# Low halves of the score weights moved from Pool to VectorE in the ranking, with shorter norm chains and a reordered start of the values

**Profiler page.** How to read it: one execution, slowest core, us unless ns; L and a number is a source line. 1 busy time by engine, 2 the same in 40 slices (tenths; PEclk the granted TensorE clock), 3 DMA queues, 4 the chain that set the end, 5 groups by cost and what they waited for, 6 DMA issues and landing times.

```text
span 1769.9 us, 24022 instructions
## 1 busy us (share of the span) xinstructions
PE 1687.3 (95%) x8695; PEld 1482.3 (84%) x8695; DVE 1354.5 (77%) x2747; ACT 723.3 (41%) x1121; POOL 655.1 (37%) x376
## 2 busy tenths in 40 slices
PE   4799999999799999889999979999999999999998
PEld 1678877877599999889999979999999988888886
DVE  6546655674369999689999768888877788888897
ACT  3246546543444343344444333333333343333333
POOL 1222312334347574621111135555543454433330
PEclk9899999999899999899999989999999999999999
DMA  9122242433043433456777799999989899999993
GB/s 370 45 106 85 96 177 85 143 119 131 12 139 118 144 125 97 128 182 244 276 282 288 288 378 364 334 356 347 328 294 325 279 336 385 384 386 383 383 384 119
DMA packets 162011, 417.96 MB, mean 236 GB/s; under 512 B 13568, under 2 KB 83200, under 8 KB 156032
## 3 DMA queue, kind: packets, MB, share of 16 engines
q1 hardware_dynamic: 113536, 266.88, 42.4%
q0 software_dynamic: 36864, 134.23, 20.9%
q10 hardware_dynamic: 11520, 15.73, 2.4%
HBM read 373.80 MB, written 42.99 MB: 235 GB/s over the span
## 4 chain that ended last, share of the span: by engine, by line
PE 81%; DVE 13%; DMA 3%; POOL 1%; issue 1%; ACT 1%; SPq 0%; DVEq 0%; ACTq 0%
PE bank L910 30%; PE bank L854 22%; PE bank L658 10%; PE bank L898 5%; PE bank L816 5%; PE bank L833 1%; DMA arena<-w_ada 1%; DVE arena L1513 1%; PE bank L684 1%; PE bank L747 1%; DMA gates<-gates_scratch 1%; DVE slots L1445 1%; PE bank L726 1%; DMA gates_scratch<-stage 1%; DVE idx L1452 1%
## 5 line engine op out<-in xcount | busy, mean ns | idle before, releaser
L854 PE MATMUL bank<-h_split,u_split 128*128 128x384 f32 x3072 | 560.8, 338 | 7.2 <-POOL u_split L560 7.2
L854 PEld LDWEIGHTS bank<-h_split,u_split 128*128 128x128 f32 x3072 | 538.0, 189 | 13.3 <-POOL u_split L560 9.1
L910 PE MATMUL bank<-v_late,a_late 128*128 128x512 f32 x1440 | 326.7, 389 | 0.0
L910 PEld LDWEIGHTS bank<-v_late,a_late 128*128 128x128 f32 x1440 | 270.2, 188 | 56.1
L578 POOL DMA_INDIRECT rows<-eu,idx x128 | 178.7, 1396 | 354.0 <-DVE dots L1434 332.4
L578 POOL DMA_INDIRECT rows<-ev,idx x128 | 179.7, 1404 | 252.7 <-DVE row_sum L1541 226.1
L550 POOL TENSOR_TENSOR block_split<-arena,block_split 128x1024 fp32r<-128x1024 f32 x50 | 122.8, 2460 | 318.1 <-ACT block_split L972 318.1
L1121 ACT ACTIVATE gelus<-bank 128x384 f32<-128x384 f32 x128 | 62.9, 492 | 379.9 <-PE bank L854 379.8
L910 PE MATMUL bank<-v_split,a_split 128*128 128x512 f32 x864 | 207.0, 393 | 9.1 <-DVE a_split L1592 9.1
L910 PEld LDWEIGHTS bank<-v_split,a_split 128*128 128x128 f32 x864 | 162.6, 189 | 41.8 <-issue 9.4
L1541 DVE SCALAR_TENSOR_TENSOR row_sum<-rows,agate,row_sum 128x1024 f32<-128x1024 f32 x127 | 162.6, 1281 | 4.2 <-DVE row_sum L1541 0.5
(11 more groups left out here) (230 smaller groups left out, 2380.9 us busy)
## 6 DMA issues: line engine op xcount, KB each, us to landing
u_raw<-euT SPq DMA_DIRECT2D x128, 512.0 KB
v_raw<-ev SPq DMA_DIRECT2D x128, 512.0 KB
arena<-w_blocks SPq DMA_DIRECT2D x50, 512.0 KB, 9.0
arena<-w_ada SPq DMA_DIRECT2D x12, 2048.0 KB, 8.2
gates_scratch<-stage SPq DMA_DIRECT2D x24, 1024.0 KB
gates<-gates_scratch SPq DMA_DIRECT2D x64, 384.0 KB
gelu_scratch<-gelus ACTq DMA_DIRECT2D x80, 192.0 KB, 3.4
gelus<-gelu_scratch SPq DMA_DIRECT2D x80, 192.0 KB
```

Source lines behind the costliest of these rows:

```text
L854: last = pe.matmul(ps[6 + b][:, 0:TD], us[:, b, wp, k * P:(k + 1) * P], hs[:, xp, k, 0:TD], start=(k == 0 and q == 0), stop=(k == DC - 1 a ...
L910: last = pe.matmul(ps[2 * t + f][:], a[:, ap, t * P:(t + 1) * P], v[:, vp, f * 512:(f + 1) * 512], start=(first and q == 0), stop=True, sk ...
```

**Starting point.**

| what | value |
|---|---|
| median of 3 runs | 1772.61 us (1771.83 to 1773.21) |
| profiled execution, its own time | 1771.79 us |
| span of its trace | 1769.9 us |
| granted TensorE clock, mean | 0.98 |
| PE busy | 1687.3 us (95%) |
| DVE busy | 1354.5 us (77%) |
| ACT busy | 723.3 us (41%) |
| POOL busy | 655.1 us (37%) |
| chain that ended last, shares | PE 81%, DVE 13%, DMA 3%, POOL 1% |
| POOL, low halves of score weights (line 560) | 40 of 2427 ns |

**Task.**

```python
def peer(h, w_query, sub_keys, expert_u, expert_v):
    qry = (h @ w_query).reshape(B, S, PEER_HEADS, 2, PEER_HALF)     # 8 heads, 2 x 128
    sc = jnp.einsum('bshpd,hpnd->bshpn', qry, sub_keys)             # 128 keys
    top_s, top_i = lax.top_k(sc, 16)
    cand = top_s[..., 0, :, None] + top_s[..., 1, None, :]
    best, flat = lax.top_k(cand.reshape(B, S, PEER_HEADS, 256), 16)
    experts = i1 * 128 + i2                                         # from top_i and flat
    g = jax.nn.softmax(best, axis=-1)
    ...
    act = jax.nn.gelu(jnp.einsum('td,tkd->tk', xt, expert_u[et]), approximate=False) * gt
    return jnp.einsum('tk,tkd->td', act, expert_v[et])

h = modulate(rmsnorm(x, norm1_g), shift1, scale1)       # x is 512 x 1024
proj = h @ w_in                                         # two attention branches and gates
merged = sigmoid(ga) * ya + sigmoid(gb) * yb
x = x + gate1 * (merged @ w_out)
h2 = modulate(rmsnorm(x, norm2_g), shift2, scale2)
x = x + gate2 * peer(h2, w_query, sub_keys, expert_u, expert_v)   # 16384 experts
return rmsnorm(x, final_g)
```

**Change tried.** The low halves of the score weights in the ranking are made by VectorE instead of Pool, at four places of `rank`: ahead of the wait for the scores, in the middle of the first index search, after the second one, and at the end. The reciprocal roots of the first two norms are computed for four columns of tokens and spread over the partitions by a matmul with a diagonal; the second norm's chain has fewer passes. The halves of the merged branches are made as they come instead of all at the end. Two of the transposes of x run during the second norm. The exponentials of the last head are made after chunk 33 instead of 37. One score chunk moves from the ranking to the stretch ahead of the values, the first gates are loaded ahead of the later value chunks, and some dot products and row sums of the last tokens move to later chunks. The last tile of the output is finished in two halves. The semaphores and the remaining order are adapted. The core of the diff:

```diff
-EARLY = PER_HEAD * HEADS + 6
+EARLY = PER_HEAD * HEADS + 5
-BEFORE = 6
+BEFORE = 7
-DOTS_G = DOTS_RANK + GROUPS // 4 + BEFORE
-DOTS_BY = 32
-ACC_FROM = 33
-ACC_F = 38
+DOTS_G = DOTS_RANK + GROUPS // 4
+DOTS_BY = 34
+ACC_FROM = 35
+ACC_F = 34
+SPREAD_BANK = (3, 6)
+TURN_BANK = (4, 2, 4, 4, 4)
...
# SyncE: the loads ahead of the values
-            sp.wait_ge(g_out[0], 16 * PIECES * GROUPS // 32)
-            for i in range(RING):
+            for n in range(2):
+                sp.wait_ge(g_out[n], 16 * PIECES * GROUPS // 32)
+            v_load(0)
+            gate_load(0)
+            v_load(1)
+            gate_load(1)
+            for i in range(2, RING):
                 v_load(i)
-            sp.wait_ge(g_out[1], 16 * PIECES * GROUPS // 32)
-            for i in range(GT):
-                gate_load(i)
-            sp.dma_start(gfb, gf_row.to_broadcast([P, D])).then_inc(gf_in, 16)
+            gate_load(2)
...
# Pool
-            u_low(0)
-            u_low(1)
             for n in range(HEADS):
-                u_low(PER_HEAD * n + 2)
-                u_low(PER_HEAD * n + 3)
                 if n:
                     index_picks(n - 1)
                 if n + 2 < HEADS:
                     query_low(n + 2)
-                u_low(PER_HEAD * n + 4)
-                u_low(PER_HEAD * n + 5)
...
-            for c in range(PER_HEAD * HEADS + 2, EARLY + 2):
-                u_low(c)
-                if c == PER_HEAD * HEADS + 3:
-                    index_picks(HEADS - 1)
+            index_picks(HEADS - 1)
...
# TensorE: sums of squares by token, spread over the partitions by a matmul with a diagonal
-                    pe.matmul(ps[SUM_BANKS[first // DC]][:], ones, squares[:, k % 2, :], ...)
+                    for t in range(TT):
+                        last = pe.matmul(ps[7][:, t:t + 1], squares[:, k % 2, t * P:(t + 1) * P], ones[:, 0:1], ...)
+            def spread(n):
+                pe.wait_ge(diag_ready, n)
+                pe.matmul(ps[SPREAD_BANK[n - 1]][:], ones, rstd[:], start=True, stop=True).then_inc(rstd_ready, 1)
...
+            pe.wait_ge(x_ready, DC)
+            turn(0, x, 0)
+            spread(2)
+            turn(1, x, 1)
...
# TensorE: the last token tile of the values, half by half
-            for t in range(ND):
+            for t in range(ND - 1):
                 for e in range(LATE):
                     values(NK - LATE + e, a_late[:, e], v_late[:, e], tiles=[t], final=(e == LATE - 1))
+            for f in range(2):
+                for e in range(LATE):
+                    values(NK - LATE + e, a_late[:, e], v_late[:, e], tiles=[ND - 1], halves=[f], final=(e == LATE - 1))
...
# ScalarE
-                if kind == "up" and m == DC - 1:
-                    for k in range(DC):
-                        merged_high(k)
...
+                if kind == "up":
+                    for k in range(max(0, m - 1), m if m < DC - 1 else DC):
+                        merged_high(k)
...
-                modulate(1, mul2, 3, [k])
-                sa.wait_ge(h_ready, DC + k + 1)
-                act_(hs[:, 0, k, :], h[:, k, :], ACT.Copy).then_inc(hi_ready, 1)
+                sa.wait_ge(norm_part, DC + k + 1)
+                act_(hs[:, 0, k, :], h[:, k, :], ACT.Identity, bias=part(3, k)).then_inc(hi_ready, 1)
...
-                if c == EARLY - 1:
+                if c == PER_HEAD * HEADS + 1:
                     best_gates(HEADS - 1)
...
# VectorE: the norms
-                step(nv.reciprocal(rstd[:], rstd[:]))
+                step(nv.reciprocal(rms[:], rms[:]))
+                for t in range(TT):
+                    ins = nv.tensor_scalar(rstd[:, t * P:(t + 1) * P], ident, rms[:, t:t + 1], None, ALU.mult)
+                ins.then_inc(diag_ready, 1)
...
             for k in range(DC):
-                nv.tensor_tensor(h[:, k, :], x[:, k, :], rstd[:], ALU.mult).then_inc(norm_part, 1)
+                nv.scalar_tensor_tensor(h[:, k, :], ps[SPREAD_BANK[1]][:], mul2[:, k:k + 1], x[:, k, :], ALU.mult, ALU.mult).then_inc(norm_part, 1)
+                if k:
+                    h_low(k - 1)
...
# VectorE: rank(i)
+                c0 = PER_HEAD * i + 2
+                u_low(c0)
                 step.wait_apart(score_ready, i * 2 + 2 + FREE)
...
-                for c, t in every:
+                for k, (c, t) in enumerate(every):
+                    if k == 5:
+                        u_low(c0 + 1)
                     nv.max_index(ti[:, c, t, 0:8], tv[:, c, t, 0:8], sc[:, c, t, :])
...
+                u_low(c0 + 2)
                 if finish_before:
                     finish(i - 1)
                     row_index(i - 1)
...
-
+                u_low(c0 + 3)
+
+            u_low(0)
+            u_low(1)
             for i in range(HEADS):
                 rank(i, finish_before=i > 0)
...
+            for c in range(PER_HEAD * HEADS + 2, EARLY):
+                u_low(c)
             finish(HEADS - 1)
...
             for c in range(EARLY + BESIDE, STASHED):
                 u_low(c + 2)
-                dot(DOTS_G - (STASHED - c))
```

More of the change, by code:

```diff
@@ L43 @@
 DOTS_RANK = DOTS_HEAD * (HEADS - 1)
-DOTS_G = DOTS_RANK + GROUPS // 4 + BEFORE
-DOTS_BY = 32
-ACC_FROM = 33
-ACC_F = 38
-SUM_BANKS = (7, 7, 0)
+DOTS_G = DOTS_RANK + GROUPS // 4
[4 more added lines that the diff above has]
+TURN_BANK = (4, 2, 4, 4, 4)
 FREE = 1
@@ L196, in build @@
         tsum = sb("tsum", [P, TT])
+        hsum = sb("hsum", [P, TT])
         trms = sb("trms", [P, TT])
+        rms = sb("rms", [P, TT])
         ident = cst[:, K_ID:K_ID + P]
@@ L384, in build @@
         sp_hi_ready, sp_split = sem("sp_hi_ready"), sem("sp_split")
+        diag_ready, rstd_ready = sem("diag_ready"), sem("rstd_ready")
         swa_scored, max_ready, swa_exp, prob_ready, probT_done, probT_ready, oa_done, oa_out = map(sem, (
@@ L389, in build @@
         sig_ready, merged_ready, x_ready = map(sem, ("sig_ready", "merged_ready", "x_ready"))
-        w_hi, w_split, y_hi, y_split, h1_hi, h1_split, m_hi, m_split = map(sem, (
-            "w_hi", "w_split", "y_hi", "y_split", "h1_hi", "h1_split", "m_hi", "m_split"))
+        w_hi, w_split, y_hi, y_split, h1_split, m_hi, m_split = map(sem, (
+            "w_hi", "w_split", "y_hi", "y_split", "h1_split", "m_hi", "m_split"))
         q_in = [sem("q_in0"), sem("q_in1")]
@@ L527, in _ @@
             for i in range(NK):
+                if i == NF:
+                    sp.dma_start(gfb, gf_row.to_broadcast([P, D])).then_inc(gf_in, 16)
                 if STASHED + RING + i < NK:
@@ L536, in _ @@
                         gelu_load(i + RING)
-            for n, t in enumerate((3, 0, 1, 2)):
+            for n, t in enumerate((3, 0, 1)):
                 sp.wait_ge(y_ready, n + 1)
                 sp.dma_start(out[t * P:(t + 1) * P, :], z[t]).then_inc(y_out, 16)
-            sp.wait_ge(y_out, 16 * TT)
+            sp.wait_ge(y_ready, 5)
+            for f in range(2):
+                sp.dma_start(out[2 * P:3 * P, f * 512:(f + 1) * 512], z[2][:, f * 512:(f + 1) * 512]).then_inc(y_out, 16)
+            sp.wait_ge(y_out, 16 * (TT + 1))
         @block.gpsimd
@@ L555, in query_low @@
                 nc.gpsimd.tensor_tensor(q_parts[n % 2][1], q_raw[n % 2], q_parts[n % 2][0].bitcast(F32), ALU.subtract).then_inc(q_split, 1)
-            def u_low(c):
-                pool.wait_ge(u_hi, c + 1)
-                nc.gpsimd.tensor_tensor(us[:, c % 2, 1, :], ut[:, c % RING, :], us[:, c % 2, 0, :].bitcast(F32), ALU.subtract).then_inc(u_split, 1)
             def index_picks(n):
@@ L612, in rms_sum @@
                     pe.wait_ge(sq_ready, first + k + 1)
-                    pe.matmul(ps[SUM_BANKS[first // DC]][:], ones, squares[:, k % 2, :], start=(k == 0), stop=(k == DC - 1)).then_inc(sq_summed, 1)
+                    for t in range(TT):
+                        last = pe.matmul(ps[7][:, t:t + 1], squares[:, k % 2, t * P:(t + 1) * P], ones[:, 0:1], start=(k == 0 and t == 0),
+                                         stop=(k == DC - 1), skip_group_check=True)
+                    last.then_inc(sq_summed, 1)
+            def spread(n):
+                pe.wait_ge(diag_ready, n)
+                pe.matmul(ps[SPREAD_BANK[n - 1]][:], ones, rstd[:], start=True, stop=True).then_inc(rstd_ready, 1)
             def ada_sum(n, b, bank, col):
@@ L623, in _ @@
             ada_sum(0, 0, ps[6], 0)
+            spread(1)
             pe.wait_ge(cact_ready, 1)
@@ L821, in _, with turn @@
             rms_sum(DC, squares2, [DC - 1])
+            def turn(j, a, t):
+                if j >= 2:
+                    pe.wait_ge(turned, 2 if j == 2 else 2 * j)
+                for f in range(2):
+                    for k in range(4):
+                        last = pe.transpose(ps[TURN_BANK[j] + f][:, k * P:(k + 1) * P], a[:, 4 * f + k, t * P:(t + 1) * P], ident)
+                    last.then_inc(turn_done, 1)
+            pe.wait_ge(x_ready, DC)
+            turn(0, x, 0)
+            spread(2)
+            turn(1, x, 1)
             def project(n):
```

(98 more changed lines are left out.)

**Outcome.** Change in run time: +0.44%.

The changed kernel takes 1781.06 us, median of 6 runs (1779.73 to 1781.80), the kernel before 1773.38 us in 6 runs; the ratio is 1.0044, 95% interval 1.0031 to 1.0056. The profiled execution took 1781.73 us with a span of 1779.9 us; PE is busy 1700.9 us, DVE 1407.8, ACT 714.8, POOL 563.4, and the mean granted clock is 0.98.

A forecast was written before the change was run, and what follows sets the result against it. It took TensorE and VectorE as both full in the ranking, with VectorE setting the pace after the change. Its terms, 20 - 12 - 7 - 9 - 5 - 2 = -15 us, gave 1757 us, range 1736 to 1774 us.

The forecast's parts named there:

- the move: Ranking: low halves go from Pool to VectorE, which then sets the pace while TensorE idles; eight heads lose about 20 us.
- "an estimate": Ranking: VectorE's new two-input operations queue behind Pool's query subtraction and index products, 4 us of waits a head.
- the waits of before: Ranking, kernel before: three waits of VectorE on Pool a head, about 7 us.
- The sum of the head: Ranking: 4.9 us of subtractions and 4 us of new waits on VectorE make a head about 32 us.
- The forecast's own worst case: Ranking: nearly every Pool operation stops VectorE, head 35.5 us, 48 us lost, kernel 1785 us; slower overall had 0.13.
- The gain of 12 us after the ranking: After the ranking: earlier index products, exponentials and slots fill idle TensorE, 12 us with the neighbouring stretch.
- The first norm: Start of 70 us, TensorE busy 37.3 us: a gain of 5 us.
- the merged halves: Around the second norm: made earlier, they share a 9 us gain with the four-column root and shorter chain.
- the second norm: TensorE idle 11.3 of 76 us around it; four-column root, shorter chain and earlier merged halves give 9 us.
- The gap ahead of the values: Before the values, TensorE idle 9.1 of 39 us: gates loaded ahead and one more score chunk give 7 us.
- The halved last tile: End of the kernel: last output tile finished in two halves, a gain of 2 us.

**Why the prediction was wrong.**

It forecast 1757 us and a gain; the kernel takes 1781.06 us, a loss of 0.44%.

**The main cause.** In the ranking VectorE's subtractions for the score weights queue behind Pool's remaining operations, and TensorE now waits for them. With the low halves put back on Pool and everything else of the change kept, the kernel takes 1742.42 us, so the move costs 38.6 us, where 20 were forecast, and the rest gains 30.9 us, where 35 were forecast. With Pool's remaining operations cut away and VectorE's subtractions kept whole, a head of the ranking takes 29.4 us instead of 36, and the ranking is as long as with the low halves on Pool. With Pool's operations whole and the subtractions made for 64 of 1024 columns, the ranking is 13 us longer than that, a third of the 39 us that both together cost.

**The mechanism was forecast, its size was not.** The prediction said that VectorE's two-input operations would queue behind Pool's, gave "an estimate" of 4 us of such waits a head, and from that a head of about 32 us and about 20 us for eight heads. That estimate is the step that failed. VectorE's busy time in a head is 26.9 us with Pool's operations cut and 35.0 us with them whole: 8.1 us of waits, twice the estimate. The third to sixth heads take 35.4 to 36.8 us each, and the eight together lose 30.6 us. The prediction had put the waits of before at 7 us (6.9 us with the low halves on Pool) and the new ones well under that, without a reason. Pool does keep less: its busy time a head fell from 18.3 to 11.2 us. But the waits rose to 8.1 us, because four long two-input operations were added to VectorE and two of Pool's places now meet them: the subtraction ahead of the slots meets the query weights (5.24 us instead of 1.22), and the two around the change of heads meet the index products (6.68 us instead of 2.45). The sum of the head has a gap besides: 28.4 - 7 + 4.9 + 4 is 30.3 us and not 32; the 1.7 us between are named nowhere, and VectorE was in fact idle for 1.4 us in a head of 36.49 us.

The forecast's own worst case, in which nearly every Pool operation stops VectorE in full and a head takes 35.5 us, was close to what came. That its 1785 us are close to 1781.06 us is in part luck: it had the ranking lose 48 us, against 30.6 us in the heads, and set 35 us of gains against that, where the other stages gave 20.6 us.

The Trainium skill, in "SBUF — State Buffer", section "SBUF: two separate sides", states that VectorE and GpSimd take their shared port pair as an exclusive lock for a whole instruction, and that a VectorE operation with two inputs from SBUF needs it beside a GpSimd operation that reads SBUF. The traces agree: such an operation of 64 elements lasted 4.18 us beside Pool's 4.68 us, while one-input index searches beside Pool kept their 0.28 us.

**Why the same waits were harmless before.** With the low halves on Pool VectorE also waits about 7 us a head, but its 28.9 us then stay under TensorE's 29.5, and the operations that wait feed nothing that TensorE needs soon. After the change the operation that waits is the one that TensorE needs: its waits for the score weights went from 7.2 us to 36.2 us in the run. Five of them, 21.8 us, stand in the heads. After such a wait the clock costs too: the score chunk that followed 4.4 us of idle TensorE lasted 6.88 us and the next one 4.32, and the granted clock of that head is 0.91 on average, between its levels of 1.2 and 2.4 GHz. The five chunks behind the five waits took about 11 us more than five others; with the waits that is 33 us, about what the heads lost.

**The gain of 12 us after the ranking** came to 5.4 us, and 4.2 us of these are a score chunk that had moved out of that stretch, so 1.2 us are left. The earlier exponentials of the last head were placed after score chunk 33; but that chunk ran late: its low half stands last in the last head's chain on VectorE, behind the picks, TensorE stood 11.7 us for it, up to 757.25 us, and the exponentials came at 767 us. Only some 2 us of this wait are Pool's: with Pool's operations cut away TensorE still stood 9.7 us before this chunk, and 9.6 us with all of the work on VectorE. The place in VectorE's order makes the rest, and the prediction had no term for it. With the low halves on Pool the stretch is 12.3 us shorter than before, 8.1 us of it without the moved chunk: the larger part of the term was there, and hung on a premise, a TensorE that is not held up, which the other half of the change took away.

**The other terms.** The first norm, the merged halves and the second norm were to give 14 us and give 10.3 us. The gap ahead of the values was to give 7 us; the stretch with the one-hot matmuls is 4.1 us shorter with a chunk of 4.2 us more in it, and TensorE is never idle in 38 us where 9.1 of 39 were. The halved last tile was to give 2 us, and from TensorE's end to the end of the span it took 0.9 us more than before: VectorE reaches the second half 3.0 us after TensorE's end. The values and the tail together give 0.8 us. In sum these would have been enough: without the move they carry the kernel to 1742.42 us.

**The chances.** Faster had 0.80. The 15 us by which it was to win were the difference of two sums of 20 and 35 us, and the cost, the less certain one, was given as one guess. The strongest way to slower that the text named, nearly every Pool operation stopping VectorE in full, is the one that came: 8.1 us of waits stand against some 9 us of Pool's work a head.

**What to carry to other kernels.**

Before work moves between Pool and VectorE, list the two-input operations of VectorE that will run beside what Pool keeps, and take for each the whole length of the Pool operation that it can meet; a busy share that falls on Pool does not make these waits fall. Ask then whether another engine needs the operation that waits: a chain with some room bears such a wait, one that feeds TensorE's next weights does not. Here taking all of Pool's operations onto VectorE was better than leaving two of them (1754.13 against 1781.06 us), and leaving the low halves on Pool was better still (1742.42 us). Look as well at what stands last in a chain: in all four kernels that made the low half of the late score chunk behind the last picks TensorE stood 9.6 to 11.7 us for it, whatever Pool did.

**What the runs showed of the hardware.**

In these traces a VectorE operation that waits for Pool is booked as busy while it waits, so a busy VectorE of 35 of 36 us held 8 us of waiting; only the mean of one operation (1664 against 1224 ns) and its neighbours show it. Where two operations of each engine met, they were served in turn: of the two subtractions behind two index products each waited for one product, 6.68 us for the pair instead of 2.45, and Pool's pair took 6.57 us instead of 4.78. How long an operation waited did not hang on its own size: 64 columns instead of 1024 took the pair from 6.68 us to 4.72 us only, and the 2.0 us are its work.
